# Two banks in turn for the first half of the output projection

## What was changed

Blocks 0, 1, 2, 4 and 6 of the first half stay in bank 7; blocks 3, 5 and 7 go to bank 4. A block now waits for the copy of the last block in its own bank; block 3, the first in bank 4, waits for the copy of the last stick-breaking values out of it. Block 4 of the second half, which is in bank 4, waits for all eight copies. The number and order of instructions other than waits are as before.

```diff
+    O_BANK = (7, 7, 7, 4, 7, 4, 7, 4)
+    O_PRIOR = [max([p for p in range(o) if O_BANK[p] == b], default=None) for o, b in enumerate(O_BANK)]
...
         def first_heads(o, i):
             if i == 0:
-                e.wait_ge(q["po_ev"], o) if o else e.wait_ge(q["mod"], 4)
-            out_half(o, 0, i, 7)
+                if O_PRIOR[o] is not None:
+                    e.wait_ge(q["po_ev"], O_PRIOR[o] + 1)
+                elif O_BANK[o] == 4:
+                    e.wait_ge(q["head_v"], HN["sb", 3] + 1)
+                else:
+                    e.wait_ge(q["mod"], 4)
+            out_half(o, 0, i, O_BANK[o])
...
             elif o == 4:
-                e.wait_ge(q["head_v"], HN["sb", 3] + 1)
+                e.wait_ge(q["po_ev"], 8)
...
         def first_heads(o):
             e.wait_ge(*o_done(0, o))
-            act(PART_O[:, o, :], PS[:, 7, :], ACT.Copy, "po_ev")
+            act(PART_O[:, o, :], PS[:, O_BANK[o], :], ACT.Copy, "po_ev")
```

## What the kernel has to compute

```
diff_o = rmsnorm(diff_attention(dq, dk, dv), ...)          # 4 heads of 128
sb_o   = rmsnorm(stick_breaking_attention(sq, sk, sv), ..) # 8 heads of 64, two to a tile
mix = concatenate([diff_o, sb_o]) @ w_o                    # 1024 x 1024
x = x + rmsnorm(mix, attn_post_norm)
```

## The kernel as it stood

| | before |
|---|---|
| median of 3 runs | 1473.08 us (1468.37 to 1475.03) |
| profiled execution | 1474.06 us, its span 1472.3 us |
| TensorE busy (PE) | 1385.2 us, 94% |
| VectorE busy (DVE) | 843.0 us, 57% |
| ScalarE busy (ACT) | 629.5 us, 43% |
| granted TensorE clock, mean | 0.968 of full speed |
| chain that ended last | PE 81%, DVE 8%, ACT 6%, issue 3%, DMA 2% |

### Its profile

How to read it: one execution, slowest core, us unless ns; L and a number is a source line. 1 busy time by engine, 2 the same in 40 slices (tenths; PEclk the granted TensorE clock), 3 DMA queues, 4 the chain that set the end, 5 groups by cost and what they waited for, 6 DMA issues and landing times.

```text
span 1472.3 us, 16920 instructions
## 1 busy us (share of the span) xinstructions
PE 1385.2 (94%) x6720; PEld 1115.0 (76%) x6720; DVE 843.0 (57%) x1246; ACT 629.5 (43%) x1004; POOL 38.3 (3%) x34
## 2 busy tenths in 40 slices
PE   6989978897999999999798999999989999999995
PEld 5667656575888888888795777788878888888885
DVE  5566767537776767776555544346475554444335
ACT  5344555533555544332442545444454333333233
POOL 3000000003001200000000000000000000000000
PEclk9899998998999999999798999999999999999998
DMA  6433221132323223565112111223203432223321
GB/s 221 142 110 134 77 62 43 29 130 77 138 86 98 90 99 100 180 227 193 44 64 74 58 58 44 72 86 103 98 30 114 154 120 99 95 91 100 100 86 58
DMA packets 45610, 146.69 MB, mean 100 GB/s; under 512 B 4795, under 2 KB 11963, under 8 KB 45148
## 3 DMA queue, kind: packets, MB, share of 16 engines
q1 hardware_dynamic: 45532, 145.61, 29.3%
HBM read 142.18 MB, written 3.41 MB: 99 GB/s over the span
## 4 chain that ended last, share of the span: by engine, by line
PE 81%; DVE 8%; ACT 6%; issue 3%; DMA 2%; SPq 0%; DVEq 0%; ACTq 0%
PE PS L324 24%; PE PS L326 23%; PE PS L325 23%; DVE wlo L290 1%; ACT whi L279 1%; PE PS L947 1%; ACT L L1087 1%; PE PS L938 1%; PE PS L818 1%; DVE mt L1548 1%; DVE X L1554 1%; DVE Z L1554 1%; PE PS L515 1%; PE PS L912 1%; PE PS L593 1%
## 5 line engine op out<-in xcount | busy, mean ns | idle before, releaser
L290 DVE TENSOR_TENSOR wlo<-raw,whi 128x1024 fp32r<-128x1024 f32 x206 | 253.8, 1238 | 398.6 <-ACT whi L279 398.3
L324 PE MATMUL PS<-Hhi,whi 128*128 128x512 f32 (+1 forms) x1104 | 430.4, 390 | 28.8 <-DVE wlo L290 11.2
L325 PE MATMUL PS<-Hlo,whi 128*128 128x512 f32 (+1 forms) x1104 | 421.4, 382 | 0.0
L326 PE MATMUL PS<-Hhi,wlo 128*128 128x512 f32 (+1 forms) x1104 | 421.2, 382 | 0.0
L279 ACT ACTIVATE whi<-raw 128x1024 fp32r<-128x1024 f32 x206 | 216.4, 1055 | 268.6 <-DMA raw<-in_w_down 119.6
L324 PEld LDWEIGHTS PS<-Hhi,whi 128*128 128x128 f32 x1104 | 210.9, 191 | 84.7 <-issue 30.6
L326 PEld LDWEIGHTS PS<-Hhi,wlo 128*128 128x128 f32 x1104 | 210.9, 191 | 39.9
L325 PEld LDWEIGHTS PS<-Hlo,whi 128*128 128x128 f32 x1104 | 211.1, 191 | 37.5 <-issue 0.7
L324 PE MATMUL PS<-Dhi,whi 128*128 128x512 f32 (+1 forms) x384 | 143.6, 374 | 0.0
L326 PE MATMUL PS<-Dhi,wlo 128*128 128x512 f32 (+1 forms) x384 | 143.3, 373 | 0.0
L325 PE MATMUL PS<-Dlo,whi 128*128 128x512 f32 (+1 forms) x384 | 143.2, 373 | 0.0
(11 more groups left out here) (373 smaller groups left out, 1833.9 us busy)
## 6 DMA issues: line engine op xcount, KB each, us to landing
raw<-in_w_up SPq DMA_DIRECT2D x88, 512.0 KB, 3.5
wm<-in_w_mod SPq DMA_DIRECT2D x48, 512.0 KB, 3.8
raw<-in_w_down SPq DMA_DIRECT2D x44, 512.0 KB, 3.5
raw<-in_w_g SPq DMA_DIRECT2D x16, 512.0 KB, 3.5
raw<-in_w_out SPq DMA_DIRECT2D x8, 512.0 KB, 3.4
raw<-in_w_o SPq DMA_DIRECT2D x8, 384.0 KB, 3.3
X<-in_x SPq DMA_DIRECT2D x4, 512.0 KB, 9.8
raw<-in_w_sq SPq DMA_DIRECT2D x4, 512.0 KB, 4.6
```

Of the source, the lines that this page charges most:

```text
L290: e.tensor_tensor(wlo[i % NS], raw[i % NS], whi[i % NS].bitcast(f32), ALU.subtract).then_inc(q["w_lo"], 1)
L324: e.matmul(o, lhs[0], rhs[0], start=first, stop=False, skip_group_check=own)
L325: e.matmul(o, lhs[0], rhs[1], start=False, stop=False, skip_group_check=own)
L326: return e.matmul(o, lhs[1], rhs[0], start=False, stop=last, skip_group_check=own)
```

## Expected

The prediction put TensorE at the head of the chain where the change acts: 5.7 us of waits go, 3.9 us count, weighed as 3.3 for a possible clock fall, taking 1473.08 to 1469.8 us, range 1465 to 1474.5 us.

## On the chip

About level: a run takes 0.42% less time than it did.

| | before | after |
|---|---|---|
| median, 13 runs each | 1473.08 us (1468.37 to 1476.15) | 1465.57 us (1463.23 to 1471.46) |
| ratio | | 0.9958, 95% interval 0.9946 to 0.9969 |
| profiled execution, its span | 1474.06, 1472.3 us | 1463.23, 1461.4 us |
| granted clock, mean | 0.968 | 0.975 |

The ratio is a gain of 6.2 us (1473.08 x 0.0042); the medians are 7.5 us apart. The time lies inside the forecast range, and nearer its low end than its centre. The 13 times of the kernel after fall into two groups: eight from 1463.2 to 1466.2 us and five from 1469.2 to 1471.5 us. The profiled execution is the fastest of them.

What follows compares the result with a forecast made beforehand.

Steps and rivals of the forecast that it cites:

- Removed waits: Projection's first half: TensorE's waits for ScalarE's copies before blocks 3 to 7 go, some 5.7 of 9.0 us.
- What keeps most of it from counting: ScalarE stops for a chunk behind X's reload; last head's square stays at 303.3 us, TensorE pauses 2.3 us before its statistic.
- Start of the second half: Projection's second half starts at about 307.0 us instead of 310.93, 3.9 us less; weighed as 3.3 us.
- The case with the fall: The new 2.3 us pause lowers TensorE's clock, products 0.43 us apart; the gain at the second half shrinks to about 1.6 us.
- What follows ... is released by TensorE and moves along: Second half, norm and up projection are released by TensorE and shift with the gain; the second half's banks are free in time.
- the sentence on how the time could end slower: Shifted pauses bring more 1.2 GHz stretches: some thirty products at 0.43 instead of 0.23 us cost 6 us, time 1476 us.

## Looking back

### Why the prediction came out in range, and which step of it failed

The forecast was 1469.8 us, from 1473.08; measured were 1465.57 us, ratio 0.9958. The cause of the measured outcome has two parts. Blocks 3 to 7 of the projection's first half no longer wait for ScalarE's copy of the block before, and by blocks 6 and 7 this brings the projection's second half 2.1 us earlier. The larger part is TensorE's clock: with this shift the norm behind the projection gives 0.6 us, which makes 2.8 us in both traces, and the second block's norm, over 370 us later, is met by a sooner rise of the clock, which with smaller changes behind it gave another 4.7 us in the two traces of the full change. Times here are counted from an event ahead of the second half that the change didn't move, ScalarE's rounding of the last stick-breaking tile. "The squares" are the first squares for the second block's norm, "the queries" the first copy of that block's queries.

- **Removed waits.** Forecast: some 5.7 of 9.0 us of waiting for copies. Measured: 9.0 fell to 3.2 us. This step held. Two new waits for another of ScalarE's copies, 1.2 us together, were not named.
- **What keeps most of it from counting.** Forecast: ScalarE stops for a weight chunk that lands behind the 2 MB reload of X, so the last head's square doesn't move, and TensorE gets a new pause of 2.3 us ahead of that head's statistic. Measured: a stop of 5.68 us, a square that ended 16.0 us behind the tile against 15.8 before, and a pause of 2.73 us. With only blocks 3 to 5 freed the time was that of before (ratio 1.0000), and block 6 waited 4.80 us. With X reloaded after the chunks the pause was gone and the second half started 4.6 us earlier. This step was shown.
- **Start of the second half.** Forecast: 3.9 us earlier, or 1.6 us if the clock falls again, weighed as 3.3. Measured, counted from the last stick-breaking tile: 2.1 and 2.3 us in two pairs of traces, with a granted clock of 0.63 behind the pause. The case with the fall was given too little weight: all three traces with these waits had the fall. A kernel that freed only blocks 6 and 7 had a pause of 0.51 us, no fall, and was 1.9 us ahead of the full change here: the extra freedom of blocks 3 to 5 bought a longer pause and lost by it.
- **The step that failed: "What follows ... is released by TensorE and moves along".** It did not move along at the two norms. At the one behind the projection TensorE's statistic took 1.48 us in place of 2.05, and 2.1 us became 2.8 by the squares. Between the up projection's first product and the squares everything did move along, to 0.1 us. Then the norm of the second block and the projection behind it took 40.9 us in place of 44.5, and the rest 1.1 us less, in both traces of the full change, with the same instructions. I had looked for a clock effect only as a loss, in the sentence on how the time could end slower. It came as a gain: behind the squares TensorE did 60 matmuls in 8 us at a granted clock of 1.00, where it did 33 at 0.57 before. Without the piece behind the squares the time would have been about 1470.3 us (1473.08 - 2.8, an estimate from the traces). That is close to the forecast, but by a smaller local gain and a clock effect that the forecast did not have; the total was 4.2 us lower than the forecast for a reason outside its sum.

That this piece is not owed to the two banks or the missing waits themselves is shown by one run: with 1.1 us of ScalarE work added ahead of the first norm behind the projection, the full change took 1471.75 us, at least 2.9 us more by the ratios (0.9971 or 0.9958 to 0.9991) and 5.0 to 6.2 us by the medians. Its trace shows the late rise of the clock come back, and 45.3 us from the squares to the queries. The opposite sign fits: the same work made the kernel with only blocks 6 and 7 free 5.1 us faster (1464.36 against 1469.5, ratios 0.9942 against 0.9984). There, four of five executions took under 1467 us with the work added and two of ten without it; the four had a mean granted clock of 0.974 to 0.976. The only trace is of the fifth, so that this gain sits in the same stage was not seen.

The full change doesn't have the gain each time either: of its 19 timed executions 11 lie below 1467 us and 8 between 1467.0 and 1471.5, where of 60 of the kernel before one lies below 1467. The mean granted clock goes with it, 0.973 to 0.976 in the 11 and 0.970 to 0.973 in the 8. Both traces are of executions below 1467 us, and what the 8 lacked was not traced.

What in the moment of arrival decides stays open. The squares came earlier than before by 0.2, 1.6, 1.7, 3.0, 3.8 and 7.3 us in traces without the sooner rise, and by 2.8 us in the two with it. In these two the clock fell 3.7 us ahead of the squares and was low for about 7 us; in seven others it fell 1.2 to 3.2 us ahead of them and was low for about 14 us, and in the full change with work added it fell 4.8 us ahead and was low for about 17 us.

The traces have the two levels of the granted clock: products follow one another in 0.23 us where it is 1.00, the 2.4 GHz level, and in 0.43 us where it is near 0.5, the 1.2 GHz level. Behind a wait of nearly the same length (2.81 and 2.83 us) the clock fell in the kernel before and did not in the kernel with two banks and all waits, where it stayed at 1.00. The Trainium skill, page "TensorE: Matmul & The Clock Gate", section "What's actually happening", says that recent activity sets the clock between these two levels and that the monitor doesn't restart with the kernel, so that one kernel can find its clock rising at different points. The traces agree in that equal pauses had unequal sequels, in that 1.1 us of delay moved the rise, and in that about 10 us ahead of the squares one trace of the kernel before had a clock of 0.51 and the other of 1.00. What they don't bear out is a free drift of the time: from the tile to the end, two traces of one kernel agreed to 0.2 us.

### What to carry to other kernels

Before counting a removed wait, follow the waiting engine to its next wait that the change can't move: here 5.8 us of waits went and 2.1 counted at the next stage, since ScalarE stood behind a weight chunk queued after a 2 MB reload. Moving that reload was worth another 4.6 us locally, though the whole time shows none of it (ratio 0.9949 against 0.9958, intervals overlapping). Follow a shift to the end. Compare traces from an event that the change can't move, not from the start, and look at all the times too: the traced executions need not stand for all (here both took under 1467 us, and 8 of 19 did not). And a gain of a few tenths of a per cent on a kernel with idle stretches in TensorE may be the clock in a stage far from the change: add a microsecond of harmless work and see whether the gain survives, before crediting the edit.

### What the runs showed of the hardware that was not expected

- The same 1.1 us of work on ScalarE cost 5.0 to 6.2 us by the medians (2.9 to 4.9 by the ratios) in one kernel and saved 5.1 (6.2 by the ratios) in another; the granted clock behind the second block's norm was 0.57, 1.00 and 0.50 in the same 8 us of code, in the kernel before, with the full change, and with 1 us added to it.
- Two traces of one kernel agreed to 0.2 us at every mark of the table up to the end, 1180 us behind the last stick-breaking tile (1184.8 and 1184.9, 1177.3 and 1177.3), though not every clock fall was in both, while the 284 to 288 us ahead of it varied by 4 us among ten traces.
- A clock fall cost 1.6 us in the stretch of the projection (23.4 against 21.9 us for the same waits), so that freeing blocks 3 to 5 besides 6 and 7 ended 1.9 us later than leaving them waiting.
